# The mixer's chunk matrices stored 64 columns a row, its products on diagonal quarters of the array, a shorter inversion for the sample, and norm rows loaded once

**Trace summary.** The page is one execution under the profiler, slowest core; times in us unless marked ns, Lnnn a source line. Parts: engine busy times, 40 slices in busy tenths (PEclk is TensorE's granted clock), DMA queues, the critical chain, the costliest instruction groups (busy, mean ns, idle before and its releaser), DMA issues. The chain is left out here.

```text
span 5112.1 us, 69131 instructions
## 1 busy us (share of the span) xinstructions
PE 4154.1 (81%) x26120; PEld 3446.8 (67%) x26120; DVE 2531.5 (50%) x5183; ACT 1945.9 (38%) x3341; POOL 390.1 (8%) x571
## 2 busy tenths in 40 slices
PE   7768868999875487656761679799999998999999
PEld 7657757777763254333430448699999998878787
DVE  4889856777655456889407533322222222121233
ACT  3667743333333466677635332311111111010233
POOL 1111131000000110000020001000000000000000
PEclk9889978999977599778885789899999999999999
DMA  5342333000001210000031235422112213444221
GB/s 188 98 144 72 94 96 37 17 14 14 9 9 29 83 45 23 9 4 5 4 138 66 100 110 180 140 51 50 36 48 50 50 50 128 148 140 133 84 74 59
DMA packets 332220, 361.90 MB, mean 71 GB/s; under 512 B 139075, under 2 KB 280995, under 8 KB 325102
## 3 DMA queue, kind: packets, MB, share of 16 engines
q1 hardware_dynamic: 284254, 180.12, 12.6%
q0 software_dynamic: 47760, 179.04, 10.8%
HBM read 233.22 MB, written 122.19 MB: 70 GB/s over the span
## 5 line engine op out<-in xcount | busy, mean ns | idle before, releaser
L1097 PE MATMUL fu_ps<-fu_h_hi,fu_w_lo 128*128 128x424 f32 (+1 forms) x1760 | 624.4, 355 | 33.0 <-DVE fu_h_lo L1155 31.4
L1098 PE MATMUL fu_ps<-fu_h_lo,fu_w_hi 128*128 128x424 f32 (+1 forms) x1760 | 623.6, 354 | 0.0
L1099 PE MATMUL fu_ps<-fu_h_hi,fu_w_hi 128*128 128x424 f32 (+1 forms) x1760 | 623.6, 354 | 0.0
L1338 PE MATMUL fd_ps<-fd_w_lo,fd_a_hi 128*128 128x512 f32 (+1 forms) x1088 | 427.5, 393 | 23.4 <-DVE fd_w_lo L1469 18.9
L1339 PE MATMUL fd_ps<-fd_w_hi,fd_a_lo 128*128 128x512 f32 (+1 forms) x1088 | 425.3, 391 | 0.0
L1340 PE MATMUL fd_ps<-fd_w_hi,fd_a_hi 128*128 128x512 f32 (+1 forms) x1088 | 425.0, 391 | 0.0
L1097 PEld LDWEIGHTS fu_ps<-fu_h_hi,fu_w_lo 128*128 128x128 f32 x1760 | 332.6, 189 | 40.0 <-issue 34.2
L1099 PEld LDWEIGHTS fu_ps<-fu_h_hi,fu_w_hi 128*128 128x128 f32 x1760 | 332.6, 189 | 5.8
L1098 PEld LDWEIGHTS fu_ps<-fu_h_lo,fu_w_hi 128*128 128x128 f32 x1760 | 332.6, 189 | 5.7
L1128 ACT ACTIVATE fu_gpre<-fu_ps 128x424 f32<-128x424 f32 (+1 forms) x110 | 56.1, 513 | 679.1 <-PE fu_ps L1099 679.1
L3086 PE MATMUL ap_ps<-ident,ap_lg 128*128 128x128 f32 x1088 | 196.8, 329 | 112.5 <-ACT ap_lg L3165 73.5
(11 more groups left out here) (603 smaller groups left out, 9043.8 us busy)
## 6 DMA issues: line engine op xcount, KB each, us to landing
fd_x<-x SPq DMA_DIRECT2D x48, 512.0 KB, 4.6
aT<-fu_gate POOLq DMA_DIRECT2D x22, 1056.0 KB, 7.8
fu_w_raw<-in_ffn_up SPq DMA_DIRECT2D x44, 512.0 KB, 5.4
fd_a<-aT SPq DMA_DIRECT2D x32, 704.0 KB, 4.8
x<-fd_x POOLq DMA_DIRECT2D x32, 512.0 KB, 3.0
fd_w_raw<-in_ffn_down SPq DMA_DIRECT2D x10, 1024.0 KB, 11.6
zT<-pi_zc POOLq DMA_DIRECT2D x44, 212.0 KB, 2.2
za<-pi_za POOLq DMA_DIRECT2D x16, 546.0 KB, 3.2
```

Source lines behind the costliest of these rows:

```text
L1097: pe.matmul(out, wl, hh, start=(k == 0), stop=False)
L1098: pe.matmul(out, wh, hl, start=False, stop=False)
L1099: mm = pe.matmul(out, wh, hh, start=False, stop=(k == KD - 1))
L1338: pe.matmul(out, a_hi[:, s, k, 0:n], w_lo[:, k, cols], start=first, stop=False)
```

**Timings so far.**

| what | value |
|---|---|
| time, median of 3 runs | 5115.52 us (5112.76 to 5116.84) |
| the profiled execution: its own time, its span | 5113.71 us, 5112.1 us |
| busy in the span: PE, PEld, DVE, ACT, POOL | 4154.1, 3446.8, 2531.5, 1945.9, 390.1 us |
| mixer's prompt loop, one tile | 39 us |
| mixer's sample tiles, four with their start and end | 203 us |

**Reference program.**

```python
def _wkv7_step(S, inp):
    rt, wt, kt, vt, at, bt = inp
    sa = jnp.einsum('bhvk,bhk->bhv', S, at)
    S = S * wt[:, :, None, :] + sa[..., None] * bt[:, :, None, :] + vt[..., None] * kt[:, :, None, :]
    return S, jnp.einsum('bhvk,bhk->bhv', S, rt)

def rwkv7_mix(z_rw, shift0, wkv0, W, i):
    ...
    seq = tuple(jnp.swapaxes(t, 0, 1) for t in (r4, heads(decay), k4, v4, -kk, kk * a4))
    S_T, y = lax.scan(_wkv7_step, wkv0.astype(dt), seq)
    ...

def dsa_mix(z_att, q_pos, past, W, i, top_k):
    ...
    q = rmsnorm(q.reshape(B, T, H_A, HD_A), W['q_norm'][i])
    k = rmsnorm(k.reshape(B, T, N_KV, HD_A), W['k_norm'][i])
    ki = rmsnorm(ki, W['kidx_norm'][i])
    ...
```

**Change tried.** The matrices of the inversion (X, XT, X2, X2T, T0, T1, O32, O64) keep the two diagonal blocks alone: the rows of the first chunk lie in partitions 0 to 63, those of the second in 64 to 127, and each row holds the 64 columns of its own chunk. The masks are folded to the same form by five more operations on GpSimd. Each product of four heads becomes eight products of 64 x 64, one for each head and chunk, on the array's quarter with the chunk's rows and columns. The two transposes become products with an identity block. The last product of the chain, WU, is also made chunk by chunk. For the sample, whose chunks hold 8 tokens, the inversion ends after D2, since the eighth power of its matrix is zero: nine products and their copies and additions fall away, and so do O32 and O64. In both attentions each norm row is loaded once, and VectorE copies or spreads it; in the prompt's attention the load of V moves ahead of the loads of the masks.

```diff
+        c16, c16T, c32, c64, one = [sb(x, [P, C]) for x in ("c16", "c16T", "c32", "c64", "one")]
...
-        X = sb("X", [P, H, P])
-        XT = sb("XT", [P, H, P])
-        O32 = sb("O32", [P, H, P])
-        O64 = sb("O64", [P, H, P])
+        X = sb("X", [P, H, C])
+        XT = sb("XT", [P, H, C])
+        O32 = sb("O32", [P, H, C])
+        O64 = sb("O64", [P, H, C])
         QB = sb("QB", [P, H, P])
         KM = sb("KM", [P, H, 2, P])
-        X2 = sb("X2", [P, H, P])
-        X2T = sb("X2T", [P, H, P])
-        T = [sb(f"T{j}", [P, H, P]) for j in range(2)]
+        X2 = sb("X2", [P, H, C])
+        X2T = sb("X2T", [P, H, C])
+        T = [sb(f"T{j}", [P, H, C]) for j in range(2)]
...
+        blocks = lambda k: pb[k][:, 0:H * C].rearrange("p (h t) -> p h t", h=H)
+        chunk = lambda c: slice(C * c, C * c + C)
...
+        LONG_CHUNK = ["X4T", "X8", "D3", "T16", "P1", "D4", "T32", "P2", "D5", "O32", "O64", "T4", "T5", "T6"]
+        assert DEC_SEQ <= 8
 
         def plan(tag, sample):
-            act_main, pe_main = list(ACT_MAIN), list(PE_MAIN)
+            act_main, pe_main, vec_main = list(ACT_MAIN), list(PE_MAIN), list(VEC_MAIN)
             if sample:
+                act_main, pe_main, vec_main = [[x for x in names if x not in LONG_CHUNK] for names in (act_main, pe_main, vec_main)]
...
+            for small, wide in ((c16, x16), (c16T, x16T), (c32, o32), (c64, o64)):
+                own(pool.tensor_tensor(small[:, :], wide[:, 0:C], wide[:, C:P], ALU.add))
+            own(pool.tensor_tensor(one[:, :], ident[:, 0:C], ident[:, C:P], ALU.add))
...
-                s = g["pe"]
+                s, long = g["pe"], not g["sample"]
...
-                def each(name, k, make):
-
+                def each(name, k, left, right):
+
+                    pe.sem_inc(pe_passed, 1)
                     for h in range(H):
-                        mm = make(heads(k)[:, h, :], h)
+                        for c in range(2):
+                            mm = mul(blocks(k)[chunk(c), h, :], left[chunk(c), h, :], right[chunk(c), h, :])
+                    mm.then_inc(*s.step(name))
+
+                def turn(name, k, what):
+
+                    pe.sem_inc(pe_passed, 1)
+                    for h in range(H):
+                        for c in range(2):
+                            mm = mul(blocks(k)[chunk(c), h, :], what[chunk(c), h, :], ident[chunk(c), chunk(c)])
                     mm.then_inc(*s.step(name))
...
-                for h in range(H):
-                    mm = mul(bank(2 if h % 2 else 5)[:, (h // 2) * P:(h // 2 + 1) * P], RA[hb(h)[0]:hb(h)[0] + 64, hb(h)[1], 1, :], per_head(Bc, h))
+                pe.sem_inc(pe_passed, 1)
+                for b in range(2):
+                    for c in range(2):
+                        for h in (2 * b, 2 * b + 1):
+                            mm = mul(bank(2 if h % 2 else 5)[chunk(c), b * C:(b + 1) * C], RA[hb(h)[0]:hb(h)[0] + 64, b, 1, chunk(c)], per_head(Bc, h)[:, chunk(c)])
...
-                each("X2", 0, lambda out, h: mul(out, XT[:, h, :], X[:, h, :]))
-                each("X2T", 1, lambda out, h: mul(out, X[:, h, :], XT[:, h, :]))
+                each("X2", 0, XT, X)
+                each("X2T", 1, X, XT)
...
-                vec("O64")
+                if long:
+                    vec("O64")
                 vec("X2T")
-                each("X4", 2, lambda out, h: mul(out, X2T[:, h, :], X2[:, h, :]))
-                each("X4T", 5, lambda out, h: mul(out, X2[:, h, :], X2T[:, h, :]))
-                each("D1", 3, lambda out, h: mul(out, X2[:, h, :], T[0][:, h, :]))
+                each("X4", 2, X2T, X2)
+                if long:
+                    each("X4T", 5, X2, X2T)
+                each("D1", 3, X2, T[0])
                 conv(2)
                 act("X4")
-                vec("X4T")
-                each("X8", 0, lambda out, h: mul(out, XT[:, h, :], X[:, h, :]))
+                if long:
+                    vec("X4T")
+                    each("X8", 0, XT, X)
                 vec("T2")
-                each("D2", 1, lambda out, h: mul(out, X[:, h, :], T[1][:, h, :]))
+                each("D2", 1, X, T[1])
...
-                vec("T4")
-                each("T16", 5, lambda out, h: pe.transpose(out, T[1][:, h, :], ident))
-                each("P1", 3, lambda out, h: mul(out, O32[:, h, :], T[1][:, h, :]))
+                if long:
+                    vec("T4")
+                    turn("T16", 5, T[1])
+                    each("P1", 3, O32, T[1])
...
-                each("WU", 3, lambda out, h: mul(out, T[1][:, h, :], AM[:, h, :]))
+                pe.sem_inc(pe_passed, 1)
+                for h in range(H):
+                    for c in range(2):
+                        mm = mul(heads(3)[chunk(c), h, :], T[1 if long else 0][chunk(c), h, :], AM[chunk(c), h, :])
+                mm.then_inc(*s.step("WU"))
...
-                run(g, "X2", X2[:, :, :], heads(0))
+                run(g, "X2", X2[:, :, :], blocks(0))
...
-                pe("T16")
-                run(g, "T16", X[:, :, :], heads(5))
+                if not g["sample"]:
+                    pe("T16")
+                    run(g, "T16", X[:, :, :], blocks(5))
...
+                narrow2 = lambda m: m.unsqueeze(1).to_broadcast([P, 2, C])
...
-                        op = dve.tensor_tensor(parity(out[:, :, :], q), bank(2 if q else 5)[:, 0:256].rearrange("p (b t) -> p b t", b=2), over2(m[:, :]), ALU.mult)
+                        op = dve.tensor_tensor(parity(out[:, :, :], q), bank(2 if q else 5)[:, 0:P].rearrange("p (b t) -> p b t", b=2), narrow2(m[:, :]), ALU.mult)
...
-                lower("X", X, x16)
+                lower("X", X, c16)
...
-                    op = dve.tensor_tensor(parity(XT[:, :, :], q), bt(6 + q, 1), over2(x16T[:, :]), ALU.mult)
+                    for c in range(2):
+                        op = dve.tensor_tensor(parity(XT[chunk(c), :, :], q), bt(6 + q, 1)[chunk(c), :, chunk(c)], c16T[chunk(c), :].unsqueeze(1).to_broadcast([C, 2, C]), ALU.mult)
...
-                tt(g, "T1", T[0][:, :, :], XT[:, :, :], over(ident), ALU.add)
-                lower("O32", O32, o32)
-                lower("O64", O64, o64)
+                tt(g, "T1", T[0][:, :, :], XT[:, :, :], one[:, :].unsqueeze(1).to_broadcast([P, H, C]), ALU.add)
+                if long:
+                    lower("O32", O32, c32)
+                    lower("O64", O64, c64)
                 pe("X2T")
-                dve.tensor_copy(X2T[:, :, :], heads(1)).then_inc(*s.step("X2T"))
+                dve.tensor_copy(X2T[:, :, :], blocks(1)).then_inc(*s.step("X2T"))
...
-                tt(g, "T2", T[1][:, :, :], heads(3), T[0][:, :, :], ALU.add)
+                tt(g, "T2", T[1][:, :, :], blocks(3), T[0][:, :, :], ALU.add)
...
-                pe("D5")
-                after("T5")
-                tt(g, "T6", T[1][:, :, :], heads(5), T[0][:, :, :], ALU.add)
+                if long:
+                    pe("D5")
+                    after("T5")
+                    tt(g, "T6", T[1][:, :, :], blocks(5), T[0][:, :, :], ALU.add)
...
-            loads = [(gain[:, h, :], t["q_norm"].partition_broadcast(P)) for h in range(8)]
-            loads += [(gain[:, 8 + h, :], t["k_norm"].partition_broadcast(P)) for h in range(2)] + [(gain[:, 10, :], t["kidx_norm"].partition_broadcast(P))]
+            loads = [(to, t[name].partition_broadcast(P)) for to, name in ((qgain[:, :], "q_norm"), (gain[:, 8, :], "k_norm"), (gain[:, 10, :], "kidx_norm"))]
...
+                    sp.dma_start(V[:, :, :], t["za"][0:SEQ, 640:768].rearrange("(i p) d -> p i d", p=P)).then_inc(v_ld, 16)
                     load_mask(0)
                     load_mask(1)
-                    sp.dma_start(V[:, :, :], t["za"][0:SEQ, 640:768].rearrange("(i p) d -> p i d", p=P)).then_inc(v_ld, 16)
...
-            dve.wait_ge(par, 16 * 11)
+            dve.wait_ge(par, 16 * 3)
             dve.wait_ge(const, 3)
 
-            dve.tensor_scalar(gain[:, 0:8, :], gain[:, 0:8, :], D ** -0.5, None, ALU.mult).then_inc(const, 1)
+            dve.tensor_copy(gain[:, 9, :], gain[:, 8, :])
+            dve.tensor_scalar(gain[:, 0:8, :], qgain[:, :].unsqueeze(1).to_broadcast([P, 8, D]), D ** -0.5, None, ALU.mult).then_inc(const, 1)
...
-                    loads = [(gain[:, h, :], t["q_norm"].partition_broadcast(TS)) for h in range(8)]
-                    loads += [(gain[:, 8 + h, :], t["k_norm"].partition_broadcast(TS)) for h in range(2)] + [(gain[:, 10, :], t["kidx_norm"].partition_broadcast(TS))]
+                    loads = [(to, t[name].partition_broadcast(TS)) for to, name in ((qgain[:, :], "q_norm"), (gain[:, 8, :], "k_norm"), (gain[:, 10, :], "kidx_norm"))]
...
-                    dve.wait_ge(par, 16 * 19)
+                    dve.wait_ge(par, 16 * 11)
```

(128 more changed lines are left out.)

**Forecast.** The mixer's chain of TensorE products alternating with copies was taken as the bound. Savings of 88 (prompt), 28 (sample), 8 and 4 us (attentions), less 2 for constants, sum to 126; 20 given back: 5010 us, range 4965 to 5060.

**After the run.** The edit saved 1.8% of the run time.

The changed kernel takes 5020.05 us (median of 4 runs, 5015.01 to 5033.2) against 5114.7 us: the ratio is 0.9817, with a 95% interval of 0.9805 to 0.9829, so it is 1.8% faster, by 95 us. The profiled execution took 5033.2 us, the longest of the four, with a span of 5031.6 us.

What follows compares the result with a forecast made beforehand.

Steps and rivals of the forecast that it cites:

- allowance of 20 us for the clock: Whole sum: 20 us of the 126 us given back, since shorter products leave TensorE more idle gaps.
- low price for the norm rows: Attentions: fewer norm row loads save 8 us in the prompt's attention and 4 us in the sample's.
- The prompt tile: Mixer's prompt loop: groups at 0.45 us, half of now, and shorter copies take a tile from 39.0 to 33.5 us.
- other engines and the neighbour tiles would become the bound: Prompt tile: VectorE's long run before the state update, ScalarE's table loads and neighbour tiles' work bound it at 33.5 us.
- Sixteen tiles at 5.5 us each, 88 us: Mixer's prompt loop: a tile at 33.5 us in place of 39.0 saves 88 us over 16 tiles.
- The sample term: Four sample tiles: nine groups fewer save about 7 us in each tile, 28 us.
- the case that the whole prompt loop falls to the lower level: Prompt loop: gaps drop the clock, about 45 us a tile, 5200 us in all; chance of slower 0.03.

**Why the prediction held, and which of its terms were off.**

The change made the kernel 95 us faster (5020 against 5115 us), and 5010 us had been forecast. The main cause is the mixer's prompt tile, which went from 38.94 to 33.93 us as its products took turns on two diagonal quarters of the array and its copies and additions became half as wide; to the end of the prompt tiles that makes 67 us. The sample tiles gave 10 us and the attentions with their norm rows 17; in the profiled execution, the longest of the four, an untouched part took 14 us more. That the sum came within 10 us is partly luck: the prompt tiles and the sample had been put 21 and 18 us too high, and an allowance of 20 us for the clock and a low price for the norm rows made up for most of it.

**The prompt tile: the mechanism held, and its size was nearly right.** It had been said that a group of four heads falls from 0.89 to about 0.45 us on two diagonal quarters, that the copies get shorter by 0.27 us each, and that a tile then takes 33.5 us. Groups followed each other after 0.49 us, and two in a row took 1.08 us in place of 1.98. TensorE's busy time in a tile fell from 35.7 to 30.6 us, by 5.1 and not by 6.7: among the fourteen groups counted at half of 0.89 us were two transposes, and such a transpose had taken only 0.50 us. It had also been said that other engines and the neighbour tiles would become the bound; by the profile TensorE is idle for 3.3 us of a tile before and after, so the tile got shorter as TensorE's work did.

Both shares were shown by putting them back: with the four products of one chunk issued ahead of those of the other a tile took 36.17 us (2.24 more), with copies and additions on 512 columns 35.7 (1.8 more), with both 37.40 (3.47 more). So neither carries the gain alone, and 1.5 of the 5.0 us lie in neither edit. One candidate is what a group costs beyond its order: of the 0.90 us that two groups in a row gained, the other order gave back 0.36 (1.44 against 1.08). The smaller mask products are another; neither was measured apart in the tile's length. The Trainium skill, "TensorEngine Tiling (Array Packing)", section "Key Properties", says that tiles operate independently, so that different tiles can load weights and multiply in parallel. The trace agrees: two groups took 1.08 us where the quarters take turns, 1.44 where each works four times in a row. The same page's "PSUM Bottleneck" warns that after a fourfold speedup of TensorE the copies out of the accumulators may become the bottleneck; no run here has such a speedup, and the wide copies cost 1.8 us a tile.

**Sixteen tiles at 5.5 us each, 88 us, was too much.** The loop copies the convolution's window once a tile; from the third copy on, each tile gained 5.0 us. The start of the loop gained nothing in this execution: from the first to the third copy of the window, the end of the first tile and the second, it took 78.2 us before and 78.9 after (777.9 to 856.1 and 781.8 to 860.7). The granted clock over this stretch was 0.77 in the changed kernel and 0.83 before, and ahead of it, in the first tile, 0.64 (745 to 782 us) and 0.76 (745 to 778). In the other runs with the changed mixer the stretch took 75.5 to 82 us, so the share of the clock there is argued and not shown. The mixer's first window copy also came 4 us later in this execution (779 to 786 us in the other runs with the changed mixer, 780 in one with the old).

**The sample term failed.** It had been said that nine groups fewer bring about 7 us in each of the four tiles, 28 us. Measured were 10.3 us, and nothing of it can be put down to the nine groups: with the full inversion put back in the sample alone its tiles took 184.7 us, between the 187.2 and 182.3 of two traces with the short one. The narrower products and copies with the full inversion thus already bring 197.5 to 184.7 us. What was saved in work by the short inversion was lost in the clock. With less for TensorE to do between its waits, its granted clock in the sample fell from 0.79 to 0.57, for long stretches the lower of its two levels, 1.2 GHz; with the full inversion it was 0.72. With the short inversion and 36 unused products a tile in TensorE's waits the clock was 0.81 and the sample took 170.5 us, 16.7 less than in the changed kernel. That shows the cause from both sides, with one trace each. The Trainium skill, "TensorE: Matmul & The Clock Gate", section "What's actually happening", says that the throttled state is the default and that activity releases it; these three runs agree, at 0.57, 0.72 and 0.81.

**The allowance for the clock was right in size and wrong in place.** 20 us had been taken off the whole sum because shorter products leave gaps. The prompt loop, where most products got shorter, kept a clock of 1.00, with TensorE busy for 30.6 of 33.9 us; the sample lost 17 us. The forecast also priced the case that the whole prompt loop falls to the lower level, which didn't come: some 28 us of TensorE work doubling was put at 45 us a tile, but twice 28 is already 56, so that case would have cost more than was said.

**The norm rows were worth more than said.** 12 us had been put down for the two attentions; between the traces it is 16.5 us up to the feed-forward part, and with the two attentions' part of the change alone the kernel ran at 0.9965 of its time (0.995 to 0.9979), some 18 us. VectorE's first wait in the prompt's attention fell from 36.2 to 23.2 us.

**What stays open.** The first feed-forward half, whose code is the same, took 1041.0 us in the one trace before, 1046.5 with the norm rows alone, and 1049 to 1068 in six traces with the changed mixer. In it TensorE waited 1.6 and 3.8 us for VectorE's low parts of the weights in the two traces with the old mixer, and 5.5 to 13.0 in the six. Its length differs among executions; whether the changed mixer has a share in that is not settled.

**What to carry to other kernels.**

When a block-diagonal product is cut into its blocks, put the blocks on different quarters and issue them in turn: the same products in another order cost 1.44 and not 1.08 us for two groups in a row. Before taking work away from TensorE, look at the stretch's granted clock: where TensorE already waits much (busy 144 of 203 us, clock 0.79), less work can cost as much as it saves, as nine groups fewer did here. Loads of many small copies of one row ahead of a first operation are worth counting: with eight loads fewer one such operation waited 13 us less.

**What the runs showed of the hardware.**

Products that nobody uses made a stretch faster: 289 more matmul records in the sample tiles raised the granted clock from 0.57 to 0.81 and took 16.7 of 187.2 us off (11.8 against the other trace with the same sample code, 182.3 us). And with 569 more records, those of the full inversion, TensorE's busy time in that stretch stayed at 130 us, at a granted clock of 0.72.
